# Quartered reciprocals, carried columns on GpSimd and a later tanh in a fused transformer block

**Trace summary.** The page is one execution under the profiler, slowest core; times in us unless marked ns, Lnnn a source line. Parts: engine busy times, 40 slices in busy tenths (PEclk is TensorE's granted clock), DMA queues, the critical chain, the costliest instruction groups (busy, mean ns, idle before and its releaser), DMA issues.

```text
span 2606.9 us, 39870 instructions; the slowest of 8 cores (2588.0 to 2606.9 us)
## 1 busy us (share of the span) xinstructions
PE 2268.7 (87%) x10815; PEld 1024.8 (39%) x10815; DVE 1494.3 (57%) x2661; ACT 1445.8 (55%) x2498; POOL 855.3 (33%) x1081
## 2 busy tenths in 40 slices
PE   4658877788899889988999989999899998999799
PEld 1423333343344434443444434444344443444233
DVE  4455676266765677465764556545565455562384
ACT  3326444166545666366763667646777367783452
POOL 2343463224532254123532144222342223221042
PEclk9879989899999999999999999999999999999999
DMA  7847788833456333643345424454233542226234
GB/s 144 164 124 166 166 188 189 224 126 104 119 149 190 98 117 98 211 133 103 102 142 179 120 90 116 126 174 125 87 108 117 177 117 83 81 77 190 74 122 138
DMA packets 118628, 348.82 MB, mean 134 GB/s; under 512 B 15728, under 2 KB 21616, under 8 KB 117872
## 3 DMA queue, kind: packets, MB, share of 16 engines
q0 software_dynamic: 70496, 254.87, 35.7%
q1 hardware_dynamic: 47920, 91.39, 12.5%
HBM read 329.99 MB, written 48.76 MB: 145 GB/s over the span
## 4 chain that ended last, share of the span: by engine, by line
PE 58%; DVE 12%; issue 10%; DMA 7%; ACT 6%; POOL 5%; DVEq 0%; ACTq 0%; SPq 0%; POOLq 0%
PE dd L594 22%; PE dd L948 10%; PE dd L907 6%; PE dd L887 6%; DMA kept_d<-WR 5%; PE dd L719 4%; DVE SCR L1436 2%; DVE SCR L1494 2%; PE dd L771 2%; PE dd L674 2%; POOL SCR L529 2%; ACT PT L1170 2%; PE dd L892 1%; POOL SCR L577 1%; DVE SCR L1478 1%
## 5 line engine op out<-in xcount | busy, mean ns | idle before, releaser
L594 PE MATMUL dd<-HT,WR 128*128 128x512 bf16 (+1 forms) x3648 | 917.7, 389 | 81.7 <-DVE SCR L1441 68.5
L465 POOL DMA_DIRECT2D WR<-kept_d x448 | 249.6, 557 | 1003.8 <-PE dd L594 391.8
L594 PEld LDWEIGHTS dd<-HT,WR 128*128 128x128 bf16 x3648 | 356.2, 100 | 529.2 <-issue 165.0
L1170 ACT ACTIVATE PT<-dd 128x1024 bf16<-128x1024 f32 (+4 forms) x472 | 384.6, 827 | 175.3 <-PE dd L894 94.3
L1436 DVE SCALAR_TENSOR_TENSOR SCR<-dd,VEC,SCR 128x511 f32<-128x511 f32 x352 | 263.0, 747 | 264.4 <-ACT ZZ L1191 263.4
L577 POOL TENSOR_TENSOR SCR<-SCR 128x512 f32<-128x512 f32 x176 | 225.0, 1278 | 373.7 <-DVE SCR L1441 336.4
L948 PE MATMUL dd<-SCR,WR 128*128 128x512 bf16 x1408 | 328.8, 384 | 19.8 <-DMA WR<-w_dn 17.0
L1190 ACT ACTIVATE SCR<-dd,VEC 128x512 f32<-128x512 f32 x352 | 274.2, 780 | 111.7 <-PE dd L594 107.5
L887 PE MATMUL dd<-QTA,KR 80*128 80x512 bf16 x896 | 272.7, 387 | 52.0 <-ACT PT L1170 30.6
L1439 DVE SCALAR_TENSOR_TENSOR SCR<-dd,VEC,SCR 128x510 f32<-128x510 f32 x352 | 263.5, 749 | 38.2 <-DVE SCR L1436 1.8
L1017 ACT ACTIVATE SCR<-XT 128x512 bf16<-128x512 f32 x128 | 80.8, 631 | 307.8 <-DVE XT L1271 297.6
(11 more groups left out here) (137 smaller groups left out, 2807.2 us busy)
## 6 DMA issues: line engine op xcount, KB each, us to landing
WR<-kept_d POOLq DMA_DIRECT2D x252, 512.0 KB, 4.2
WR<-kept_d POOLq DMA_DIRECT2D x112, 352.0 KB, 4.1
XS<-xT SPq DMA_DIRECT2D x112, 256.0 KB, 5.0
WR<-kept_d POOLq DMA_DIRECT2D x84, 256.0 KB, 3.2
kept_d<-WR POOLq DMA_DIRECT2D x36, 512.0 KB, 8.7
XT<-xT SPq DMA_DIRECT2D x64, 256.0 KB, 6.2
yT<-OST SPq DMA_DIRECT2D x64, 256.0 KB, 6.0
WR<-w_up POOLq DMA_DIRECT2D x22, 512.0 KB, 8.9
```

The lines of the kernel that those rows point to most:

```text
L465: pool.dma_start(out=w_slot(n), in_=loads[n][0]).then_inc(ld_w[n % SLOTS], 16)
L594: mm = pe.matmul(PSB[bank][:, 0:cols], wt[:, k, cc * 128:(cc + 1) * 128], src[:, k, 0:cols], start=(k == 0), stop=(k == KC - 1))
L1170: act.activation(PT3[m % 3][:, q0:end], DD[m % 2][:, q0:end], AF.Exp, scale=0.125).then_inc(a_pt, 1)
```

**Old kernel.**

| What | Value |
|---|---|
| time, median of 3 runs | 2602.97 us (2601.15 to 2777.96) |
| profiled execution: its own time, and its span | 2607.97 us, 2606.9 us |
| spans of the 8 cores | 2588.0 to 2606.9 us |
| PE busy | 2268.7 us, 87% |
| DVE busy | 1494.3 us, 57% |
| ACT busy | 1445.8 us, 55% |
| POOL busy | 855.3 us, 33% |
| mean granted TensorE clock, slowest core | 0.955 |

**Computes.**

```python
# x: 8 x 4096 x 1024; D_FF = 2816; conv width 3; 8 heads of 64
attn = softmax(scores) @ v                       # divided by the sum of the exponentials
x = x + concat([pool, attn]) @ w_out
x = x + cross_attention(rms_norm(x), memory)
def conv_ffn(h):
    up = h @ w_up                                # 2 * 2816 columns
    up = conv(up, conv_w) + conv_b               # each channel: taps t-2, t-1, t
    gate, val = up[..., :D_FF], up[..., D_FF:]
    return (silu(gate) * val) @ w_down
x = x + conv_ffn(rms_norm(x))
```

**Modification.** Three things are done. The reciprocals of a pair of heads are taken in four pieces of 128 columns, each at its own place in the order, where there were two of 256. The carried columns are added by GpSimd, for gate and value of a group in one instruction, just ahead of their product; VectorE's second tap now frees the bank, and the computation of the next tile's carried columns moves behind the last group's join. The tanh of a group moves from behind its own value to behind the next gate's centre tap, and waits for GpSimd's addition.

```diff
@@ together: values(m)
-                later.extend([("rec", h - 1), ("rec", h), ("mix", h // 2)])
+                later.extend([("rec", (h // 2, n)) for n in range(4)] + [("mix", h // 2)])
@@ build_program
+    GAVL = f32(5632, 2048).rearrange("p (v j t) -> p j v t", v=2, j=2)
@@ pool_program
                 elif what == "gated":
                     pool.wait_ge(v_empty, ENTRY0[i] + entries.index(("val", m)) + 1)
+                    pool.tensor_tensor(GAVL[:, m % 2, :, 0:2], GAVL[:, m % 2, :, 0:2], ZC[:].rearrange(
+                        "p (v g) t -> p g v t", v=2)[:, m], op=ALU.add).then_inc(g_carry, 1)
+                    pool.wait_ge(g_carry, NC * i + m + 1)
                     pool.tensor_tensor(VL[m % 2], GA[m % 2], VL[m % 2], op=ALU.mult).then_inc(g_mul, 1)
@@ act_program
+        def tanh(i, g):
+            act.wait_ge(g_carry, NC * i + g + 1)
+            if g:
+                act.wait_ge(v_act, NC * i + g)
+            act.activation(TH, GA[g % 2], AF.Tanh, scale=0.5).then_inc(a_tanh, 1)
@@ act_program: stretch, behind the centre tap of a gate or value
-                elif what == "gated":
-                    act.wait_ge(v_empty, ENTRY0[i] + entries.index(("gate", m)) + 1)
-                    if m:
-                        act.wait_ge(v_act, NC * i + m)
-                    act.activation(TH, GA[m % 2], AF.Tanh, scale=0.5).then_inc(a_tanh, 1)
+                    if not val and c:
+                        tanh(i, c - 1)
+                elif what == "act" and m == NC - 1:
+                    tanh(i, m)
@@ dve_program: emptied(e)
-                    own(dve.scalar_tensor_tensor(A[:, 2:T], pp[:, 0:T - 2], vcol(V_CW + ch * 3), A[:, 2:T], op0=ALU.mult,
-                                                 op1=ALU.add))
-                    dve.tensor_tensor(A[:, 0:2], A[:, 0:2], ZC[:, ch, :], op=ALU.add).then_inc(v_empty, 1)
-                    if (kind, g) == ("val", NC - 1):
-                        carry()
+                    dve.scalar_tensor_tensor(A[:, 2:T], pp[:, 0:T - 2], vcol(V_CW + ch * 3), A[:, 2:T], op0=ALU.mult,
+                                             op1=ALU.add).then_inc(v_empty, 1)
@@ dve_program: carry()
-                dve.wait_ge(v_empty, e0 + entries.index(("val", NC - 1)) + 1)
@@ dve_program: stretch, behind the join of a group
+                    if m == NC - 1:
+                        carry()
@@ dve_program: stretch, "rec"
-                    x, z = 256 * (m % 2), 256 * (m % 2) + 256
-                    if m % 2 == 0:
-                        dve.wait_ge(a_end, 8 * a + m + 2)
+                    pair, n = m
+                    if n == 0:
+                        dve.wait_ge(a_end, 8 * a + 2 * pair + 2)
+                    x, z = 128 * n, 128 * n + 128
                     own(dve.reciprocal(DN[:, x:z], DN[:, x:z]))
```

More of the change, by code:

```diff
@@ L309, in build_program @@
         sem(n) for n in ("v_xadd", "v_ht", "v_xqd", "v_xod", "v_empty", "v_act", "v_own"))
-    g_add, g_sum, g_mul, g_sq, g_own = (sem(n) for n in ("g_add", "g_sum", "g_mul", "g_sq", "g_own"))
+    g_add, g_sum, g_carry, g_mul, g_sq, g_own = (
+        sem(n) for n in ("g_add", "g_sum", "g_carry", "g_mul", "g_sq", "g_own"))
     loads, first, kept = [], {}, {}
```

**Outcome.** Run time went down by 0.85%.

The changed kernel takes 0.9915 of the time before (95% interval 0.990 to 0.993): a median of 2582.92 us against 2603.37 us. By the ratio that is 22 us less (0.0085 x 2603); further down, too, a ratio is turned into us by taking it of 2603 us.

What follows compares the result with a forecast made beforehand. TensorE was taken to bound the kernel where the change acts, but not everywhere. About 40 us of stops regained, some 7 us from a steadier clock, less 4 us at the end: 43 us, so 2560 us, range 2520 to 2600 us.

Steps and rivals of the forecast that it cites:

- within 2%: Whole kernel: the time after stays within 2% of the time before, chance 0.61; faster by over 2% had 0.35.
- TensorE's stops bound these stretches: Up projection beside attention: TensorE stands still 68.5 us for banks VectorE empties, 30.6 us for scores awaiting the exponential.
- about 40 of these 99.1 us come back: Up projection beside attention: about 40 us of TensorE's 99.1 us of stops for banks and scores would be regained.
- needs only the value's taps and the small addition: ScalarE's tanh, moved behind the next centre tap, needs only these two there; before, it sat 7.54 us, blocking exponentials.
- the strongest way given for a slower end: GpSimd's in-order queue delays addition, tanh and product, 0.3 us for each of 176 groups: 2656 us; slower by over 2%, 0.04.
- the reciprocals, holding VectorE for 3.37 us: VectorE beside attention: two reciprocals block it 3.37 us each; four pieces of about 0.85 us let other work between.
- their total work stays the same: Reciprocals on VectorE: cut into four pieces of about 0.85 us, they keep the same total work.
- about 25 us of the small additions' 79.1 us was waiting: VectorE's 352 small additions: 79.1 us against 53.5 us at their median, so about 25 us was waiting.
- the last tile loses 2 to 4 us: Last tile, without attention: VectorE waits for GpSimd's product, 3.83 us per group becoming 3.9 to 4.0, losing 2 to 4 us.
- a steadier one adds some 7 us: TensorE's clock falls after longer stops; fewer such stops would steady it and gain some 7 us.

**Why the prediction was right in its range and its direction, and what it had wrong.**

**The main cause.** The change gains 22 us (0.9915 of before, 0.990 to 0.993) because two of its parts gain 75 us and the third takes 53 us back. With the later tanh alone the kernel took 0.9758 of before (63 us less), with the quartered reciprocals alone 0.9959 (11 us less), with both 0.9711 (75 us less). Adding the carried columns on GpSimd, and making the tanh wait for that, brings this to 0.9915.

**Where the gain is.** ScalarE takes its work in order. Before, the tanh of a group stood behind its own value and waited for VectorE's join of the group before, 200.1 us in all, and the exponentials of the attention stood behind the tanh. TensorE lost 62.6 us waiting for those exponentials. With the later tanh alone the wait at the tanh was 1.3 us and TensorE's stops for exponentials 15.4 us. Over all kernels the time falls as the sum of TensorE's stops for banks and for exponentials falls, and where the gain is large nearly all of it is in the exponentials (us, slowest core of each kernel; the last two times lie within each other's interval):

| Kernel | time, of before | stops for banks | stops for exponentials | sum of both | wait at the tanh |
|---|---|---|---|---|---|
| before | 1 | 68.5 | 62.6 | 131.1 | 200.1 |
| quarters alone | 0.9959 | 57.5 | 62.4 | 119.9 | 196.8 |
| whole change | 0.9915 | 47.9 | 71.0 | 118.9 | 177.2 |
| quarters, late tanh waits for the value | 0.9808 | 60.2 | 36.9 | 97.1 | 123.8 |
| late tanh alone | 0.9758 | 73.4 | 15.4 | 88.8 | 1.3 |
| whole change, but gate's columns on VectorE | 0.9722 | 64.4 | 14.8 | 79.2 | 5.8 |
| quarters and late tanh | 0.9711 | 68.0 | 15.3 | 83.3 | 3.5 |

The stops' own length is not all of it: with the later tanh alone the sum fell by 42 us, and the time by 63 us. The clock adds to it. A long stop of TensorE in the kernel before, and two windows of that trace (window, its length in us, then busy us and instructions of PE, PEld, DVE, ACT and POOL, and behind them the granted TensorE clock):

```profile
1549.71 1.01 PE L887 MATMUL dd<-QTA,KR 80*128 80x512 bf16 x2 [5.63 <-ACT PT L1170]
```

```profile
1549.70:1553.00 3.30, 3.29 (x8) 1.15 (x9) 0.41 (x2) 1.81 (x2) 2.52 (x3) 0.50 0.00 0
...
1558.65:1562.00 3.35, 3.35 (x18) 1.56 (x17) 1.76 (x4) 3.02 (x4) 1.26 (x1) 1.00 0.51 157
```

TensorE had stood still for 5.63 us until 1549.71 us. Behind that stop the granted clock was 0.50, the lower of its two levels (1.2 GHz), and 8 matmuls were done in 3.30 us; later, at 1.00 (2.4 GHz), 18 in 3.35 us. With the later tanh alone TensorE's busy time, which a lower clock lengthens, was 11.3 to 28.5 us shorter on the four cores that have the same number of matmul records in both traces.

**Where the gain went.** In the change the tanh waits for GpSimd's addition, which comes after the value's taps on VectorE and after whatever GpSimd has in front of it. The tanh's wait is 177.2 us, TensorE's stops for exponentials 71.0 us, no better than before. One stop in full: VectorE finished the value at 1552.66 us, GpSimd was in 5.32 us of window sums and began the addition at 1556.45 us, ScalarE stood 4.35 us and TensorE 3.57 us. With the addition back on VectorE, but the tanh made to wait for the value, the time was 0.9808: 25 us of the loss is the wait for the value, 28 us what GpSimd adds, each good to some 7 to 10 us. With GpSimd adding the value's columns only, and the tanh waiting for the gate alone, it was 0.9722: the instruction on GpSimd is nearly harmless, the tanh's dependence on it is not. How the 28 us split between GpSimd's order and the addition's own latency was not separated in time. In the trace both are there: of the 75 tanhs that waited in the seven stretches with attention (core 4), 14 had an addition that began over 0.3 us after the value's taps, 39 us together, and each addition took about 0.2 us with a hand-over of some 0.15 us on either side. GpSimd's addition with the tanh left at its old place was not run.

**Point by point.** The prediction gave 2560 us, 2520 to 2600 us, and 2582.92 us lies inside, on the slow side; "within 2%" was its likeliest case. That it lies inside is in part luck: the gain of the later tanh and the loss at its new wait were both put too low, and the two errors offset.

- That TensorE's stops bound these stretches, 68.5 us for banks and 30.6 us for exponentials, 99.1 us together: right in kind, as the table shows, but the 30.6 us are one of four rows of that wait; all four hold 62.6 us. It was there that most could be had: the fastest kernel, 75 us faster, still had 68.0 us of stops for banks and 15.3 us of the others.
- That about 40 of these 99.1 us come back: too high for the whole change. The sum went from 131.1 to 118.9 us, 12 us less, all of it in the stops for banks. It was the net of two larger terms, 75 us of time gained and 53 us lost.
- That the late tanh "needs only the value's taps and the small addition", as if those were always there: this step failed. It is the wait that kept the tanh's part from paying, 177.2 us where 1.3 to 5.8 us remain if the tanh needs only the gate.
- That GpSimd works in order and its sums would delay the tanh: it was the strongest way given for a slower end, priced at 0.3 us for each of 176 groups, about 53 us. The mechanism was there, but that price agrees with the 53 us lost by chance: about half of the loss was the wait for the value, which the price left out, and it came off a gain of 75 us that had been put too low.
- That the reciprocals, holding VectorE for 3.37 us, are a cause beside the tanh: right, and the smaller one. The quarters alone gave 11 us, with stops for banks of 57.5 us in place of 68.5. That their total work stays the same, at 0.85 us a piece, was nearly so: a piece took 0.922 us and their busy time went from 108.4 to 112.9 us.
- That about 25 us of the small additions' 79.1 us was waiting: right as a reading, but it was not saved. The join went from a mean of 0.691 to 0.826 us, 23.8 us over 176 joins.
- That the last tile loses 2 to 4 us, 3.9 to 4.0 us per group: right in kind, too low in size. It lost 6.2 us (84.0 to 90.2), at 4.08 us per group.
- That the clock falls after the longer stops and a steadier one adds some 7 us: right in kind, as the two windows above show. TensorE's busy time, for the same number of matmul records, fell by 1.3 to 29.8 us from core to core, 7 us in the median; but on core 4, the slowest after, by 2.5 us (2255.0 to 2252.5), with a mean granted clock of 0.952 before and 0.953 after.

**What to carry to other kernels.**

When an instruction is moved on an engine that works in order, write down what it waits for at its new place and what stands behind it there; here the place was worth 63 us and a wait added with it took 53 us. Hand a small step to a less busy engine only if nothing urgent comes to depend on that engine's queue: with the tanh freed from it, an addition on GpSimd for the value alone cost a few microseconds (0.9722 of before, against 0.9711 without it). A change of several parts that moves little is worth running part by part.

**What the runs showed of the hardware that was not expected.**

A wait can turn up at another instruction when the one that waited is taken away. Before, VectorE's two-column addition with both inputs in SBUF took 0.96 us where its median is 0.152 us, and it ended together with a GpSimd instruction (timeline of the kernel before):

```profile
1533.83 1.27 POOL L546 TENSOR_TENSOR ACC<-ACC,XS 128x512 f32<-128x512 f32 x1 [0.20 <-POOL XS L542]
...
1534.15 0.96 DVE L1441 TENSOR_TENSOR SCR<-SCR,ZC 128x2 f32<-128x2 f32 x1
```

After, the join, which also reads two tensors from SBUF, took 1.43 us instead of 0.69 us beside a GpSimd instruction that had begun 0.15 us earlier:

```profile
1533.04 1.04 POOL L544 TENSOR_TENSOR XS<-XS 128x512 f32<-128x512 f32 x1
1533.19 1.43 DVE L1484 SCALAR_TENSOR_TENSOR SCR<-SCR 128x512 bf16<-128x512 f32 x1
```

The first ends at 1535.11 us, with GpSimd's 1535.10 us; the second ends 0.54 us after GpSimd's 1534.08 us. The taps, which have one input in PSUM and one in SBUF, kept their mean (0.744 to 0.749 us) in every run. The Trainium skill, page "SBUF — State Buffer", section "Who interferes with whom", says that a VectorE instruction with two SBUF inputs contends with a GpSimd instruction that reads SBUF; the trace agrees, with 0.74 us added to that join. Taking the additions off VectorE did not take the wait away: they stood 25.6 us above their median before (79.1 - 53.5), and the joins 23.8 us above their old mean after. With the later tanh and the additions back on VectorE, the join's mean was 0.698 us and the addition's 0.250 us, which fits; that it is the same wait was not shown by a run of its own.

GpSimd's addition of 128 x 4 values took a mean of 0.211 us, close to the 0.199 us of a 16-column copy before.
